# Two hgrn heads as filling of the last delta-rule group, the hg tiles in the first three groups, and later near decays

## What was changed

The tile list gives each of the first three groups two hgrn heads (before: 3, 3, 2) and the own tiles of hg (3, 3, 2). The last group is filled with the tiles of hgrn heads 6 and 7 and with the eight own tiles of bz (before: eight of hg and eight of bz). The near decays, which need all eight hgrn heads, go from gap 0 to the first gap of the last group that has a unit of bz, which the program works out as gap 2; their Exp goes from gap 1 to 3 and the near products from gap 2 to 4.

```diff
     delta_tiles(0)
-    for g, heads in enumerate(((0, 1, 2), (3, 4, 5), (6, 7))):
+    for g, gates in enumerate(((0, 1, 2), (3, 4, 5), (6, 7))):
         delta_tiles(g + 1)
-        for h in heads:
+        for h in (2 * g, 2 * g + 1):
             hgrn_tiles(h)
-    for tag in ("hg", "bz"):
-        for h in range(HEADS):
-            add(tag, h, "in2", IN2[tag] + h, "own")
+            add("hg", gates[h - 2 * g], "in2", IN2["hg"] + gates[h - 2 * g], "own")
+        for h in gates[2:]:
+            add("hg", h, "in2", IN2["hg"] + h, "own")
+    for h in (HEADS - 2, HEADS - 1):
+        hgrn_tiles(h)
+    for h in range(HEADS):
+        add("bz", h, "in2", IN2["bz"] + h, "own")
...
-    _first = NO["bq" if _g == 0 else "bk", _g + 1] if _g + 1 < GROUPS else NO["hg", 0]
-    _last = NO["bk", _g + 2] if _g + 2 < GROUPS else NO["hg", 0] if _g + 1 < GROUPS else NO["out2", 0]
+    _first = NO["bq" if _g == 0 else "bk", _g + 1] if _g + 1 < GROUPS else NO["hf", HEADS - 2]
+    _last = NO["bk", _g + 2] if _g + 2 < GROUPS else NO["hf", HEADS - 2] if _g + 1 < GROUPS else NO["out2", 0]
...
+NEAR_AT = next(s for s in range(GAPS) if any(n >= NO["bz", 0] for n, _ in FILL[GROUPS - 1][s]))
...
-                if s == 1:
+                if s == NEAR_AT + 1:
                     act.wait_ge(near_in, 1)
                     fn(hE6, hE6, ACT.Exp).then_inc(near_exp, 1)
...
-                dve.wait_ge(tile_evac, NO["hg", 0])
+                dve.wait_ge(tile_evac, NO["hi", HEADS - 1] + 1)
...
-                if s == 0:
+                if s == NEAR_AT:
                     near_decays()
-                elif s == 2:
+                elif s == NEAR_AT + 2:
                     near_products()
```

## The computation

```python
xn = _rmsnorm(h, attn_norm_g[l])
proj = xn @ w_in[l]
a_q, a_f, a_i, a_g, b_q, b_k, b_v, b_z, b_b, b_a = jnp.split(proj, offs, axis=-1)
o_a = _hgrn2(a_q, a_f, a_i, lb_all[l])                 # heads reshaped; chunks of 64
o_a = _gated_rmsnorm(o_a, a_g, hgrn_norm_g[l])         # ... * silu(a_g)
qkv = _causal_conv_silu(jnp.concatenate([b_q, b_k, b_v], axis=-1), gdn_conv_w[l])
# gq, gk l2-normalised, 4 heads repeated to 8
o_b = _gated_delta(gq, gk, gv, beta, g)                # triangular solves of (I + tril(...)) per chunk
o_b = _gated_rmsnorm(o_b, b_z, gdn_norm_g[l])          # ... * silu(b_z)
mix = jnp.concatenate([o_a, o_b], axis=-1)
h = h + mix @ w_out[l]
hn = _rmsnorm(h, ffn_norm_g[l])
h = h + _peer(hn, peer_w_query[l], peer_sub_keys[l], peer_u[l], peer_v[l])
```

## Baseline

| what | before |
|---|---|
| time, median of 3 | 2127.03 us (2125.48 to 2129.43) |
| span of the profiled execution, slowest core | 2122.7 us |
| spans of the 8 cores in it | 2111.8 to 2122.7 us |
| TensorE busy (matmul) | 1833.7 us, 86% |
| VectorE busy | 1330.9 us, 63% |
| ScalarE busy | 915.1 us, 43% |
| mean HBM rate | 205 GB/s |

### Its profile

The page is one execution under the profiler, slowest core; times in us unless marked ns, Lnnn a source line. Parts: engine busy times, 40 slices in busy tenths (PEclk is TensorE's granted clock), DMA queues, the critical chain, the costliest instruction groups (busy, mean ns, idle before and its releaser), DMA issues.

```text
span 2122.7 us, 35556 instructions; the slowest of 8 cores (2111.8 to 2122.7 us)
## 1 busy us (share of the span) xinstructions
PE 1833.7 (86%) x15804; PEld 1777.4 (84%) x15804; DVE 1330.9 (63%) x1339; ACT 915.1 (43%) x1085; POOL 124.7 (6%) x113
## 2 busy tenths in 40 slices
PE   6999999999999999999999999979999878883001
PEld 5789999999999999999999999968898878782000
DVE  3667878855444455555557675676566575846977
ACT  4543433444343455555544344545655573631000
POOL 3000000000000000000000000000000000014820
PEclk9999999999999999999999999999999988886555
DMA  9975666665555445445445666534444365788997
GB/s 307 309 240 188 225 233 221 217 214 182 179 180 184 172 161 168 168 159 168 170 159 191 209 218 235 183 120 132 131 157 158 120 217 181 255 294 295 340 337 250
DMA packets 60457, 436.64 MB, mean 206 GB/s; under 512 B 6896, under 2 KB 7536, under 8 KB 7664
## 3 DMA queue, kind: packets, MB, share of 16 engines
q1 hardware_dynamic: 50208, 364.53, 50.6%
q0 software_dynamic: 9216, 67.11, 9.3%
q10 hardware_dynamic: 880, 2.71, 0.4%
HBM read 434.07 MB, written 0.26 MB: 205 GB/s over the span
## 4 chain that ended last, share of the span: by engine, by line
PE 76%; DVE 8%; DMA 7%; ACT 4%; POOL 3%; issue 2%; SPq 0%; DVEq 0%; POOLq 0%; ACTq 0%
PE bank L486 20%; PE bank L488 20%; PE bank L487 20%; DMA arena<-in_peer_v,arena 5%; PE bank L483 3%; DVE w_lo L1279 3%; POOL arena L1901 2%; PE bank L493 2%; ACT w_hi L857 2%; PE bank L492 2%; DMA arena<-in_w_ada 1%; DMA arena<-in_w_in 1%; PE bank L745 1%; DMA arena<-in_w_query 1%; PE bank L522 1%
## 5 line engine op out<-in xcount | busy, mean ns | idle before, releaser
L1279 DVE TENSOR_TENSOR w_lo<-arena,w_hi 128x2048 fp32r<-128x2048 f32 x304 | 694.2, 2290 | 472.1 <-ACT w_hi L857 468.8
L486 PE MATMUL bank<-h_hi,w_hi 128*128 128x256 f32 x3008 | 865.8, 288 | 20.9 <-DVE w_lo L1279 10.2
L487 PE MATMUL bank<-h_lo,w_hi 128*128 128x256 f32 x3008 | 854.5, 284 | 0.0
L488 PE MATMUL bank<-h_hi,w_lo 128*128 128x256 f32 x3008 | 854.4, 284 | 0.0
L486 PEld LDWEIGHTS bank<-h_hi,w_hi 128*128 128x128 f32 x3008 | 580.7, 193 | 27.6 <-issue 17.8
L857 ACT ACTIVATE w_hi<-arena 128x2048 fp32r<-128x2048 f32 x304 | 579.5, 1906 | 31.5 <-DMA arena<-in_w_ada 18.8
L487 PEld LDWEIGHTS bank<-h_lo,w_hi 128*128 128x128 f32 x3008 | 580.9, 193 | 0.3
L488 PEld LDWEIGHTS bank<-h_hi,w_lo 128*128 128x128 f32 x3008 | 580.3, 193 | 0.0
L866 ACT ACTIVATE arena<-bank,par 128x256 f32<-128x256 f32 x144 | 68.5, 475 | 396.1 <-PE bank L488 395.8
L833 PE MATMUL bank<-arena,same_token 128*32 128x512 f32 x8 | 6.1, 927 | 174.7 <-DVE arena L1812 174.7
L833 PEld LDWEIGHTS bank<-arena,same_token 128*32 128x32 f32 x8 | 1.2, 157 | 179.2 <-issue 177.8
(11 more groups left out here) (366 smaller groups left out, 2245.0 us busy)
## 6 DMA issues: line engine op xcount, KB each, us to landing
arena<-in_w_in SPq DMA_DIRECT2D x216, 1024.0 KB, 5.1
arena<-in_w_ada SPq DMA_DIRECT2D x48, 1024.0 KB, 8.1
arena<-in_w_out SPq DMA_DIRECT2D x32, 1024.0 KB, 6.3
arena<-in_w_pb SPq DMA_DIRECT2D x16, 1024.0 KB, 5.0
arena<-in_w_pa SPq DMA_DIRECT2D x16, 1024.0 KB, 5.9
arena<-in_w_query SPq DMA_DIRECT2D x16, 1024.0 KB, 16.4
arena<-in_x ACTq DMA_DIRECT2D x1, 2048.0 KB, 17.2
arena<-in_x SPq DMA_DIRECT2D x1, 2048.0 KB, 13.7
```

Of the source, the lines that this page charges most:

```text
L486: mm(bank[:, 0:T], wh, hi[:, k, :], start=first, stop=False)
L487: mm(bank[:, 0:T], wh, lo[:, k, :], start=False, stop=False)
L488: ins = mm(bank[:, 0:T], wl, hi[:, k, :], start=False, stop=last)
L1279: v.tensor_tensor(w_lo[s][:, :, :], raw[s], w_hi[m % HI][:, :, :].bitcast(F32), ALU.subtract).then_inc(split, 1)
```

## Measured

New time over old: 1.0054, so slower.

The changed kernel is slower: its time over that of the kernel before is 1.0054, with a 95% interval of 1.0040 to 1.0068, about 11.5 us. The kernel before, measured beside it, took 2125.48 to 2135.50 us in ten executions. The six comparable executions took 2137.86 to 2143.61 us; the median of all ten, 2142.74 us, also holds four executions in which one die or both ran at a lower clock.

A forecast was written before the change was run, and what follows sets the result against it. TensorE was taken to set the pace, idle about 19 us under the first three groups. Minus 10.5 in the last group, plus 4 idle, plus 1 table loads gave minus 5.5 us: 2121.5 us, range 2112 to 2131.

The forecast's parts named there:

- 8 us of stall and 2 to 3 us of slow clock: Last group: fuller filling, a full tile first and later near decays remove 8 of 9 us stall plus slow clock: minus 10.5.
- rival that the prediction priced at 2133 us: First groups' chain levels lengthen about 12 us, last group's stall only moves to its middle: 2133 us; slower given 0.19.
- Group 0 loses 7 us of filling: First three groups: the first two lose 7 us of filling each and the third gains 4.
- Evened out I put the idle time at 23 instead of 19 us: plus 4: TensorE under the first three groups: thinnest idled 9 us, thick ones 4 to 5; evened out, 23 instead of 19.
- The rival's other half: First groups: table loads and thinner filling lengthen every level of the chain, about 12 us in all; slower given 0.19.
- the plus 1: Silus of hg scattered among hgrn and delta work: up to sixteen more table loads of 1.28 us, mostly hidden, plus 1.

## Afterwards

### Why the prediction of a faster kernel was wrong

The forecast was 2121.5 us, faster by 5.5 us, in a range up to 2131 us. It came out slower by 0.54% (0.40 to 0.68%), about 11.5 us. The change lies in the four delta-rule groups, 0 to 3. In each, the filling (matmuls of the next weight tiles) is shared out by a formula over the gaps of a serial chain, and the end of a tile brings work on ScalarE and VectorE.

The main cause is that, the filling being cut anew, one tile (the second bv tile of the next group, weights of its values) now ends in gap 3, behind the opening product of level 1 of the triangular inverse, in groups 1 and 2. ScalarE then rounds the next tile only after it has copied that product. VectorE, which must split this tile (2.3 us) and convolve (5.4 us) before level 2, stands idle for 5.6 and 4.9 us first, and TensorE waits 5.0 and 5.4 us at level 2. With only six units of filling moved back to gap 2 these two waits shrank to 0.6 and 1.1 us and the ratio fell from 1.0054 to 1.0015 (1.0002 to 1.0029). With the same slip put into one group of the kernel before, VectorE idled 5.6 us for ScalarE there and that kernel took 1.0021 times its time (1.0009 to 1.0033).

- **The last group gains by fuller filling and later near decays (VectorE work for the hgrn heads): right in mechanism.** Forecast were 8 us of stall and 2 to 3 us of slow clock. Measured were 8.5 us less idle time (19.2 to 10.7 us) and 9.3 us less at the lower clock level, worth about half of that, 4.6 us. The group takes 90.8 us instead of 95.3 with about 10 us more of filling (the forecast took 16 us for the eight tiles that left, where its own 2.2 us a tile make 17.6). The gain is not firm: with the six units moved back and the same filling in the last group it took 93.6 us. The longest wait in the last group is now 2.4 us, for a weight split; for the near products TensorE waits 1.8 us, as it did before. So one half of the rival that the prediction priced at 2133 us, a stall that only moves to the middle of the last group, did not happen.
- **Group 0 loses 7 us of filling and idles a little more: right.** It takes 4.2 us less, with 2.7 us more of idle time.
- **"Evened out I put the idle time at 23 instead of 19 us: plus 4": wrong, and this is the step that failed.** Over the first three groups idle time rose from 18.5 to 32.9 us, by 14.4. The estimate took a group's idle time to depend on how much filling it has. It depends as well on the gap in which a tile ends. Group 1 loses 7 us of filling and yet lengthens by 5.2 us, and group 2, with 4 us more filling, lengthens by 14.3. The diff changes no line of the convolution; its place follows from the unit that ends a tile, and the shares of the gaps show it. With the six units back in gap 2 these two groups idle 6.0 us less and spend 12.0 us less at the lower level. That leaves 8.4 of the 14.4 us, twice the forecast of 4, so the term was also too small without the slip; what makes these 8.4 us was not isolated.
- **The rival's other half came nearer than the forecast.** It said that table loads and thinner filling would lengthen the first three groups by about 12 us. They lengthened by 15.3 us (264.0 to 279.3), though not by the table loads.
- **The clock was charged only as a gain.** Over the first three groups the time at the lower level rose from 23.8 to 42.1 us, worth about 9 us by the estimate that time there costs half of itself; the sum had no term for this. Behind the 5.0 us wait matmuls start 0.22 us apart for 3 us and then 0.12 us apart again. By the Trainium skill, "TensorE: Matmul & The Clock Gate", section HAM oscillation, a kernel whose TensorE waits for DMA again and again pays for the fall of the clock each time on top of the wait; the traces agree for these waits on VectorE, with 18.3 us more of low clock for 14.4 us more of idle time over the three groups.
- **The table loads: mostly hidden was right; the plus 1 can't be told from nothing.** Up to sixteen more were forecast; the changed kernel has 8 instructions more on ScalarE (1093 against 1085), all of them loads, and ScalarE is busy 10 us longer (925.1 against 915.1). Six loads of 1283 ns stand before silus of hg. With the silus left out ScalarE was busy 8 us less, and the kernel took 1.0053 times the time before (1.0035 to 1.0071), no different from 1.0054. The Trainium skill, "ScalarE: Activation LUTs", section What ACT_TABLE_LOAD costs, gives 1283 ns for the load, as here, and a drain of about 1380 ns beside it for each switch. An estimate from that page's two figures is 16 us of ScalarE for six loads. The trace of the changed kernel shows no such drain: for the load before a decayed Exp it has 1.29 us from its start to the next instruction (1518.60 to 1519.89).
- **What is left.** With the six units back in gap 2 the kernel was still 0.15% slower. With the hg tiles also moved from the ends of the groups to their middle two executions took 2118.04 and 2120.06 us, below all of the kernel before beside them (2121.03 to 2128.16). Most of that came as less time at the lower clock (49.6 to 38.3 us) and little as less idle time (38.9 to 37.3 us). The same move with the six units left in gap 3 gave 3.4 us in the groups instead of 7.9, and no gain in time that could be told (1.0026 to 1.0084). Why the clock holds better with the tiles inside was not isolated; it stays open. Outside the four groups the profiled execution of the changed kernel is longer too, by 1.8 us ahead of them and 4.9 us behind them (medians of the cores, 315.7 to 320.6 us behind). Without the silus of hg the part behind them took 317.3 us. With one profiled execution of each, this was not followed up.

### What to carry to other kernels

When filling is shared out by a formula, a new tile order moves not only the matmuls but everything that hangs on a tile's end on the other engines. Each engine walks the gaps in its own order. So list for each tile's end what every engine must finish before it can begin this side work, how long the side work is, and which link of the chain stands behind it, and hold that against TensorE's filling up to that link. Here the side work kept its place in VectorE's order in group 1 and still came late, because ScalarE's part had slipped behind a link of the chain. Work conserved and evened out says nothing of the time: six units of filling, one gap too late, cost about 0.4% and more than the whole gain of the last group. A stall of some microseconds is to be priced with the slow matmuls behind it.

### What the runs showed of the hardware

The lower clock level followed single waits of 5 us: after 5.01 us idle it began at 1567.7 us and lasted 3.4 us, with matmuls 0.22 instead of 0.12 us apart. It also came with shorter waits one after the other. In the changed kernel:

```profile
1525.76 0.41 PE L529 MATMUL bank<-fold_own,rows 72*128 72x36 f32 x2 [1.64 <-ACT rows L877]
1527.77 0.55 PE L493 MATMUL bank<-h_hi,w_hi 128*128 128x256 f32 x1 [1.59 <-DVE w_lo L1286]
```

Only the two small matmuls of the first row lie between these waits, and a stretch at the lower level begins at 1526.7 us, within the second wait, and lasts 6.8 us. Two orders with nearly the same idle time in the four groups (38.9 and 37.3 us) spent 49.6 and 38.3 us at that level, so idle time alone does not tell its cost.

On ScalarE an `ACT_TABLE_LOAD` took 1283 ns, and the next instruction started 1.29 us after the load's start.
